# The scatter's weights applied by ScalarE's one-hot in place of GpSimd, with 11 lone dot products a layer moved into the scatter's blocks

**Profiler page.** The page is one execution under the profiler, slowest core; times in us unless marked ns, Lnnn a source line. Parts: engine busy times, 40 slices in busy tenths (PEclk is TensorE's granted clock), DMA queues, the critical chain, the costliest instruction groups (busy, mean ns, idle before and its releaser), DMA issues. The chain is left out here.

```text
span 2327.5 us, 30806 instructions
## 1 busy us (share of the span) xinstructions
PE 2151.2 (92%) x11999; PEld 1919.5 (82%) x11999; DVE 1369.3 (59%) x2887; ACT 431.8 (19%) x1209; POOL 900.0 (39%) x810
## 2 busy tenths in 40 slices
PE   7899999769999999998989999999696998999994
PEld 5559999769999999994545546999595998999994
DVE  2537487769995555543123323757776998554546
ACT  1501211026640000000102210121113662000000
POOL 2001554567774334310021000154457776333332
PEclk9899999889999999998989999999898999999997
DMA  6230888678889999974442133098777888999995
GB/s 208 103 135 12 316 319 326 267 280 260 264 265 402 408 409 409 409 300 144 149 151 75 53 131 141 1 355 330 272 292 256 288 282 300 409 409 409 408 409 212
DMA packets 180384, 615.03 MB, mean 264 GB/s; under 512 B 19860, under 2 KB 21908, under 8 KB 179984
## 3 DMA queue, kind: packets, MB, share of 16 engines
q1 hardware_dynamic: 101392, 327.75, 37.5%
q0 software_dynamic: 78848, 285.31, 33.1%
HBM read 608.77 MB, written 4.22 MB: 263 GB/s over the span
## 5 line engine op out<-in xcount | busy, mean ns | idle before, releaser
L849 PE MATMUL bank<-x_transposed,expert_rows 128*128 128x208 f32 (+1 forms) x4096 | 711.7, 334 | 0.0
L878 PE MATMUL bank<-act,expert_rows 128*128 128x208 f32 (+1 forms) x4096 | 698.0, 334 | 11.7 <-DVE act L1551 11.4
L878 PEld LDWEIGHTS bank<-act,expert_rows 128*128 128x128 f32 x4096 | 697.1, 191 | 12.4 <-DVE act L1551 11.7
L849 PEld LDWEIGHTS bank<-x_transposed,expert_rows 128*128 128x128 f32 x4096 | 693.2, 191 | 0.3 <-issue 0.2
L1503 DVE SCALAR_TENSOR_TENSOR x_nat<-gathered_rows,gather_w,x_nat 128x1024 f32<-128x1024 f32 x256 | 328.8, 1284 | 298.9 <-DMA gathered_rows<-peer_v,gather_idx 298.0
L1495 DVE CUSTOM_DVE_ANT_0 gathered_rows<-gathered_rows,x_nat 128x1024 f32<-128x1024 f32 x256 | 329.7, 1297 | 194.8 <-DMA gathered_rows<-peer_u,gather_idx 194.3
L647 POOL DMA_INDIRECT gathered_rows<-peer_v,gather_idx x256 | 242.8, 948 | 392.4 <-DVE x_nat L1503 370.4
L647 POOL DMA_INDIRECT gathered_rows<-peer_u,gather_idx x256 | 266.6, 1041 | 227.9 <-DVE u_dot_x L1495 129.0
L632 POOL TENSOR_TENSOR hit<-hit,top_idx_f 128x1024 f32<-128x1024 f32 (+2 forms) x24 | 58.4, 2432 | 446.5 <-DVE hit L1468 446.5
L653 POOL TENSOR_TENSOR hot_a<-hot_a,slots_t 128x512 f32<-128x512 f32 x100 | 175.4, 1756 | 57.9 <-DVE hot_a L1541 57.8
L820 PE MATMUL bank<-x_transposed,peer_w_q 128*128 128x128 f32 (+2 forms) x1024 | 148.0, 305 | 3.7 <-ACT x_transposed L1025 3.7
(11 more groups left out here) (246 smaller groups left out, 1647.4 us busy)
## 6 DMA issues: line engine op xcount, KB each, us to landing
expert_rows<-peer_u_t SPq DMA_DIRECT2D x256, 512.0 KB, 5.1
expert_rows<-peer_v SPq DMA_DIRECT2D x256, 512.0 KB, 8.1
peer_w_q<-peer_w_q SPq DMA_DIRECT2D x8, 2048.0 KB, 18.0
fox_w_in<-fox_w_in SPq DMA_DIRECT2D x6, 2048.0 KB, 7.9
rg_w_in<-rg_w_in SPq DMA_DIRECT2D x4, 2048.0 KB, 17.3
rg_w_out<-rg_w_out SPq DMA_DIRECT2D x1, 4096.0 KB, 12.7
gathered_rows<-peer_u,gather_idx POOLq DMA_INDIRECT x256, 6.9
gathered_rows<-peer_v,gather_idx POOLq DMA_INDIRECT x256, 11.2
```

The source lines that it names most:

```text
L849: last = pe.matmul(ps(name, 128, 0, TDS[layer]), lhsT=EXP[slot][:, c * 128:c * 128 + 128], rhs=XT[:, c, N0:N0 + TDS[layer]], start=c == 0, ...
L878: last = pe.matmul(ps(name, 128, 0, TDS[layer]), lhsT=EXP[slot][:, c * 128:c * 128 + 128], rhs=ACTS[:, b, 0:TDS[layer]], start=b == 0, sto ...
```

**Timings so far.**

| what | us |
|---|---|
| measured time, median of 3 (2332.81 to 2340.89) | 2334.38 |
| span of the profiled execution | 2327.5 |
| PE busy, share of the span | 2151.2 (92%) |
| DVE busy | 1369.3 (59%) |
| ACT busy | 431.8 (19%) |
| POOL busy | 900.0 (39%) |
| PE, u products of 256 blocks (L849), busy; idle before | 711.7; 0.0 |
| PE, v products of 256 blocks (L878), busy; idle before | 698.0; 11.7 |
| PE, scatter of 100 groups (L863), busy; idle before | 107.4; 41.0 |
| DVE dots (L1495) x256, busy | 329.7 |
| POOL weights of 100 groups (L653), busy | 175.4 |
| DVE weighing a block (L1560) x86, busy | 85.7 |
| ACT Relu of the one-hot of b (L1121), 48 groups of layer 0, busy | 34.7 |

**Reference program.**

```python
def chunk(xb):
    q = (xb @ w_q).reshape(PEER_CHUNK, PEER_HEADS, D_KEY)
    s1 = jnp.einsum('thc,hkc->thk', q[..., :D_HALF], keys1)
    s2 = jnp.einsum('thc,hkc->thk', q[..., D_HALF:], keys2)
    v1, i1 = lax.top_k(s1, PEER_TOPK)
    v2, i2 = lax.top_k(s2, PEER_TOPK)
    ...
    sc, j = lax.top_k(cand, PEER_TOPK)
    idx = jnp.take_along_axis(cand_idx, j, axis=-1)
    g = jax.nn.softmax(sc, axis=-1)
    act = jax.nn.gelu(jnp.einsum('thkd,td->thk', u[idx], xb))
    w = (g * act)
    return jnp.einsum('thk,thkd->td', w, v[idx])
```

**Patch.** ScalarE's one-hot of the b's carries the weight g: the square of (column - b) is followed by Relu(g - g * square), which is g at the picked column and 0 elsewhere, as the square is 0 or at least 1. As g and -g differ for each token, the Relu is issued four times a group, 128 columns each, with scale and bias read from `slots_t`, where it was one instruction of 512 columns. `slots_t` gets a fifth plane for -g. GpSimd's multiplication goes, and with it a semaphore: VectorE's comparison releases TensorE directly. Of the 16 lone dots a layer 5 stay ahead of the scatter, and 11 of the 44 blocks hold two dots in place of one.

```diff
-LONE_DOTS = 16
+LONE_DOTS = 5
...
+def dots_at(b):
+    return 2 if (b - SCATTER_FROM) % 4 == 1 else 1
...
-    SLT = place("slots_t", [128, 4, TD], cell=c)
+    SLT = place("slots_t", [128, 5, TD], cell=c)
...
-        def weigh_hot(layer, n):
-            g.wait_ge(eq_ready, GROUPS_TO[layer] + n + 1)
-            hot = AHOT[:, n % HOTS, :, :]
-            g.tensor_tensor(hot, hot, SLT[:, 2, n * GRP:(n + 1) * GRP].unsqueeze(2).to_broadcast([128, GRP, NK]), ALU.mult).then_inc(hot_a_ready, 1)
...
-            for i in (1, 2):
-                moved(g, ("sl", layer, i))
-            for n in range(HOTS):
-                weigh_hot(layer, n)
-            for b in range(SCATTER_FROM, NK):
-                for n in groups_at(layer, b):
-                    if n + HOTS < GROUPS[layer]:
-                        weigh_hot(layer, n + HOTS)
-                gather(layer, done)
-                done += 1
             for n in range(done, 2 * SLOTS):
                 gather(layer, n)
...
-            act.mul(SLT[:, 3, cols], ps(name, 128, r, 2 * r), -1.0).then_inc(bank_free[at[name][0]], 1)
+            act.mul(SLT[:, 3:5, cols], ps(name, 128, r, 3 * r).rearrange("p (k t) -> p k t", k=2), -1.0).then_inc(bank_free[at[name][0]], 1)
...
-            act.activation(hot, hot, ACT.Relu, bias=ONE[:, 0:1], scale=-1.0).then_inc(hot_b_ready, 1)
+            for k in range(GRP):
+                t = n * GRP + k
+                ins = act.activation(hot[:, k, :], hot[:, k, :], ACT.Relu, bias=SLT[:, 2, t:t + 1], scale=SLT[:, 4, t:t + 1])
+            ins.then_inc(hot_b_ready, 1)
...
-                            SLT[:, 0, n * GRP:(n + 1) * GRP].unsqueeze(2).to_broadcast([128, GRP, NK]), ALU.is_equal).then_inc(eq_ready, 1)
+                            SLT[:, 0, n * GRP:(n + 1) * GRP].unsqueeze(2).to_broadcast([128, GRP, NK]), ALU.is_equal).then_inc(hot_a_ready, 1)
...
-                dot(layer, sent)
-                sent += 1
+                for _ in range(dots_at(b)):
+                    dot(layer, sent)
+                    sent += 1
```

More of the change, by code:

```diff
@@ L79, in weighed @@
     return len([s for s in range(GROUPS[layer]) if SCATTER_AT[layer][s] < b])
-DOTS_LEFT = SLOTS - 4 * DOTS_A_PICK - LONE_DOTS - BETWEEN
+def dots_at(b):
+    return 2 if (b - SCATTER_FROM) % 4 == 1 else 1
 QCOL = [NS, TT, 2 * TT]
@@ L392, in trunk @@
     act_weighed = sem("act_weighed")
-    eq_ready, hot_a_ready, hot_b_ready = sem("eq_ready"), sem("hot_a_ready"), sem("hot_b_ready")
+    hot_a_ready, hot_b_ready = sem("hot_a_ready"), sem("hot_b_ready")
     idx_ready, rows_used, dots_gelu = sem("idx_ready"), sem("rows_used"), sem("dots_gelu")
```

**Forecast.** The prediction took TensorE to set the pace where the change acts, standing still twice a layer. From 2334.4 us it took 38 at the scatter's start and 6 ahead of the v products: 2290 us, range 2278 to 2310.

**Effect.** The edit saved 2.4% of the run time.

The changed kernel takes 2280.55 us (median of 4 runs, 2275.28 to 2284.05) against 2334.16 us (2332.81 to 2340.89): the ratio is 0.9759, 95% interval 0.9737 to 0.9780. That is 53.6 us less, where the prediction had 44. The profiled execution took 2278.47 us, its span is 2276.7 us against 2327.5.

A forecast was written before the change was run, and what follows sets the result against it.

The forecast's parts named there:

- The step that failed: The sum for the whole kernel: 2334.4 less 38 at the scatter's start and 6 ahead of the v products, 2290 us.
- GpSimd holds VectorE up: In the blocks, without GpSimd's multiplication, 43 weighings of 1.0 us drop to about 0.3 and give 30 us back.
- The wait at the start: TensorE's waits at the scatter's start, 18.3 and 22.8 us, shrink to 1 to 2 us a layer: 38 us gained.
- The wait ahead of the v products: Before the v products VectorE lags less, so about 6 of TensorE's 11.7 us of waiting go.
- Behind the scatter all shifts alike: After the scatter everything moves earlier by the same amount, so the whole gain reaches the program's end.
- The way to a slower kernel: In the blocks, a Relu taking twice a Square makes ScalarE need 216 us against TensorE's 179: about 2364 us, chance 0.03.

**Why the direction was right and the size was too small.**

**The main cause.** TensorE's waits around the scatter made up 52.7 us before (41.0 ahead of its groups, 11.7 ahead of the v products) and make up 3.5 now. Both hung on VectorE: ahead of the scatter it had 16 dots to finish, and in the 44 blocks it had no idle time left. Both parts of the change are needed. With the weights alone moved to ScalarE, all 16 dots still ahead of the scatter, the kernel gained about 16 us (2323.32 against 2338.91), as the start waits of 16.5 and 19.2 us stayed. With the dots alone moved into the blocks, the weights still on GpSimd, it gained about 10 us (2328.76 against 2338.91), as 37.1 us of waits came back in the blocks and behind them. Together they gain 53.6.

**The step that failed.** The prediction added up the lengths of the waits that would go, 38 us at the scatter's start and 6 ahead of the v products, and stopped there. It gave TensorE's lower clock behind a wait no term and no reason for that (8.1 us measured), let everything behind the scatter shift alike (4.6 us were lost there), and sized both waits too small (49.2 us measured instead of 44). The mechanism of the waits was right; that the forecast came within 10 us is in part luck, as the two omissions have opposite signs.

**GpSimd holds VectorE up: foreseen, and shown.** The prediction read from one weighing of 0.99 us that ended within 0.03 us of GpSimd's multiplication that one held up the other, and expected the 43 weighings (VectorE's multiplication of a block's gelu by its factors) to drop from 1.0 us to 0.3 each and give back 30 us a layer. In layer 0 they fell from 43.6 to 11.8 us. That the multiplication itself does it, and not its place in the chain, was shown by putting a useless one back into the changed kernel: nobody waits for it, and the time rose to 2333.42 us (the kernel before took 2338.42 beside it), with weighings of 851 ns in layer 0 instead of 275.

The Trainium skill, "SBUF — State Buffer", section "SBUF: two separate sides", says that a VectorE instruction with two SBUF inputs and a GpSimd instruction that reads SBUF take one pair of ports as a whole, and the later one waits until the earlier is done. The traces agree: the weighing and the dot, which read two SBUF tensors, ended 0.03 us and 1.08 us behind the multiplication that they met, while `apply` (the product of the scatter with the blocks that are done), which reads PSUM as one input, took 897 ns on average with multiplications beside it and 908 ns without.

**The wait at the start: right place, a little too careful.** Of TensorE's waits ahead of the scatter, 18.3 and 22.8 us, 1 to 2 us were taken to remain in each layer; 0.3 us remained in both together. That is 40.7 us gained instead of 38. (The 22.8 us of layer 1 were 21.8 at the start and the rest between its later groups.) The four Relus of a group took 1.65 us, not the 1.27 of four Squares, which cost 0.3 us at most: the first one-hot was ready at 500.9 (499.26 + 1.65), TensorE came at 502.74, and its first two groups took 2.24 us, where two groups without any wait take 1.95.

**The wait ahead of the v products: mis-sized.** 6 of 11.7 us were expected to go, 8.5 went (3.2 are left). Between layer 0's blocks VectorE now waits 11.5 us for ScalarE, so it comes to their end without a backlog. (Layer 0's wait was 4.2 us, not the 4.5 that the prediction took: 0.3 of the 11.7 are a wait for a DMA in layer 1.)

**A term that was left out: the clock.** A wait of TensorE cost more than its own length. Two rows of its timeline before, the v products of layer 0 and the scatter's start in layer 1 (start us, us, instruction, [idle before, releaser]):

```profile
691.96 362.03 PE L878 MATMUL bank<-act,expert_rows 128*128 128x208 f32 x2048 [4.22 <-DVE act L1551]
...
1790.86 3.79 PE L863 MATMUL bank<-hot_a,hot_b 128*128 128x128 f32 x16 [21.84 <-POOL hot_a L653]
```

The stretches of layer 1 before, in time order: the wait at the scatter's start, the 9 us behind it, the wait ahead of the v products with the start of these (us, busy time of each engine, then the granted clock as PEclk):

```profile
core 0: us, PE busy (x) PEld busy (x) DVE busy (x) ACT busy (x) POOL busy (x), PEclk, DMA share, GB/s
...
1769.00:1791.00 22.00, 0.15 (x2) 0.15 (x1) 15.75 (x26) 3.34 (x10) 15.39 (x14) 0.62 0.95 351
1791.00:1800.00 9.00, 9.00 (x52) 9.00 (x53) 8.95 (x13) 2.54 (x9) 6.79 (x6) 0.79 0.35 131
...
1953.00:1963.00 10.00, 6.43 (x23) 6.46 (x24) 9.30 (x17) 0.00 (x0) 6.46 (x5) 0.55 0.72 207
```

The same view after, around the start of the v products:

```profile
1905.00:1912.00 7.00, 7.00 (x45) 7.00 (x45) 4.59 (x8) 0.00 (x0) 5.71 (x5) 1.00 0.91 308
```

TensorE's granted clock fell in the waits: from 1780 to 1791 us it was 0.50, the lower of its two levels, 1.2 instead of 2.4 GHz. It was low still as the work began (0.79 from 1791 to 1800 us, in layer 0 0.54 from 518 to 522 and 0.72 from 692 to 698), and later 1.00 again. In the changed kernel it is 1.00 in all blocks and at the start of layer 1's v products. So the first 512 v products of layer 1 took 86.15 us behind a wait of 7.17 us and 83.44 behind 1.47; with the weights alone moved, behind a wait of 1.46, also 83.44; and the first two groups took 3.48 us behind 18.29 us of waiting in layer 0 and 3.79 behind 21.84 in layer 1, and 2.24 and 2.18 (1.05 + 1.13) without. Over both layers the busy time of TensorE's three stages fell by 8.1 us (711.7 + 107.4 + 698.0 against 711.4 + 104.0 + 693.6), which no term of the sum held; 4.4 us of it are the v products, 1.7 in layer 0 (362.03 against 360.34) and 2.7 in layer 1, and 2.9 are those first groups.

**"Behind the scatter all shifts alike" failed by 4.6 us.** The prediction passed the whole gain on to the end of the program. The timeline of TensorE before, from layer 1's v products to the first transposes behind them:

```profile
1956.57 86.15 PE L878 MATMUL bank<-act,expert_rows 128*128 128x192 f32 x512 [7.17 <-DVE act L1551]
2043.03 249.87 PE L878 MATMUL bank<-act,expert_rows 128*128 128x192 f32 x1536 [0.31 <-DMA expert_rows<-peer_v]
2309.05 3.65 PE L750 MATMUL bank<-ident,y_t 128*128 128x128 f32 x16 [16.16 <-DVE y_t L1253]
```

and after:

```profile
1903.93 83.44 PE L864 MATMUL bank<-act,expert_rows 128*128 128x192 f32 x512 [1.47 <-DVE act L1540]
1987.68 249.87 PE L864 MATMUL bank<-act,expert_rows 128*128 128x192 f32 x1536 [0.32 <-DMA expert_rows<-peer_v]
2258.32 3.49 PE L736 MATMUL bank<-ident,y_t 128*128 128x128 f32 x16 [20.76 <-DVE y_t L1242]
```

The v products end 55.3 us earlier (1987.68 + 249.87 against 2043.03 + 249.87). Then TensorE waits for VectorE, which first has to add the last gathered row of tile 0 and normalize: 20.76 us now, 16.16 before. That chain, not TensorE, ends layer 1, and it came 50.7 us earlier: the last addition ended at 2251.33 us instead of 2302.05. With the weights moved alone TensorE waited 20.4 us there too.

**The sum, corrected.** Waits 49.2, clock 8.1, less 4.6 at the end: 52.7 us, where the prediction had 38 + 6 = 44. In the two profiled executions the stretch before the change acts ran 2.7 us longer after the change (layer 0's first picks were transposed at 421.66 instead of 418.98 us), which leaves 50.0, and their spans differ by 50.8. The medians differ by 53.6; the 2.8 us between the two lie within the spread of the runs after (2275.28 to 2284.05).

**The way to a slower kernel did not come.** It was that a Relu with scale and bias per token takes twice a Square. It took 482 ns against 392, and 1.65 us for four against 1.27. The Trainium skill, "ScalarE: Activation LUTs", section "What ACT_TABLE_LOAD costs", gives 186 ns + 0.833 ns a column with constant scale and bias, about 93 ns more for each operand read per partition, and an overlap of as much between neighbours; an estimate from it is 479 ns for the Relu and 386 for the Square, and the trace agrees (482 and 392). ScalarE was busy for 37.3 to 39.2 of each 40 us in layer 0's blocks from 520 to 640 us, so it had little room left there for slower Relus.

**What to carry to other kernels.**

The releaser at the end of a wait is the last link of a chain; ask which engine the chain stood behind. Before work is moved into a stage, find the room for it on that engine, and count as room what is lost to another engine's instruction that runs at the same time: here a GpSimd multiplication in each group left 5 us of a gain of 53.6, though nobody waited for its result. When waits of TensorE go, add what the clock gives back behind them, and look at the end of the program for the chain that comes last there.

**What the runs showed that was not expected.**

With the useless multiplication in the changed kernel the loss was larger than the waits that it made. Over both layers TensorE waited 38.2 us more than without it (41.7 against 3.5), and its three stages were busy for 15.1 us more (716.0 + 110.5 + 697.6 against 711.4 + 104.0 + 693.6). Some 10 us of that stand in a few places right behind a wait, with a granted clock of 0.66 to 0.83 around them: 4.0 us in the v products (362.13 and 85.64 us against 360.34 and 83.44), and 6.3 us in the blocks, where the group behind waits of 1.91, 2.53 and 3.76 us took 1.77, 2.07 and 2.07 us instead of 1.05, and the u block behind that 4.07, 4.67 and 3.35 us instead of 2.98 in layer 0 and 2.77 in layer 1. From 520 to 640 us the clock stayed at 1.00 in spite of waits of 0.4 to 1.6 us; the groups right behind these took 1.16 us instead of 1.05, and why is open.

A duration on GpSimd or VectorE can hold a wait that no column shows: the same multiplication took 1.04 us alone and 1.95 us beside a dot, the same dot 1.2 or 2.05 us, and both counted as busy.
